# Later matrix-memory chunks: the turned keys of four heads weighted in one VectorE operation

### What does this kernel compute?

```python
def step(carry, inp):
    C, n, m = carry
    qc, kc, vc, ic, fc = inp
    ...
    S = jnp.einsum('bhtd,bhsd->bhts', qc, kc) * W
    num = jnp.einsum('bhts,bhse->bhte', S, vc) + g[..., None] * jnp.einsum('bhtd,bhde->bhte', qc, C)
    den = S.sum(-1) + g * jnp.einsum('bhtd,bhd->bht', qc, n)
    h = num / jnp.maximum(jnp.abs(den), jnp.exp(-m_t))[..., None]
    ...
    wk = jnp.exp(a - m_new[..., None])
    gC = jnp.exp(m + FL - m_new)
    C_new = gC[..., None, None] * C + jnp.einsum('bhs,bhsd,bhse->bhde', wk, kc, vc)
    n_new = gC[..., None] * n + jnp.einsum('bhs,bhsd->bhd', wk, kc)
```

### What was edited?

For the chunks of steps 5 to 8 the keys are weighted on DVE instead of ACT. One operation multiplies the four heads' turned keys in PSUM by the four weight columns, each broadcast along its row. It stands between the multiplication of the scores (`weigh`) and the carry of the states. ACT keeps the sample tile and the chunks of steps 1 to 4.

```diff
@@ act_mlstm
             for n in range(CK):
                 if n + 1 < CK:
                     weights(n + 1)
-                    keys(n + 1)
+                    if n < MH:
+                        keys(n + 1)
                 take_outputs(n)
@@ dve_mlstm
+            def keys(n):
+
+                c = ORD[n]
+                dve.wait_ge(k_ps, n + 1)
+                dve.wait_ge(wt_done, n + 1)
+                dve.wait_ge(u_ps, 2 * (n - 2))
+                dve.tensor_tensor(kw[:, n % 2], PS[1].rearrange("p (h n) -> p h n", h=MH),
+                                  wt[:, :, (c + 1) * P - 1:(c + 1) * P].to_broadcast([P, MH, P]), ALU.mult).then_inc(kw_done, 1)
@@ dve_mlstm
             for n in range(CK):
                 if n + 1 < CK:
                     weigh(n + 1)
+                if MH <= n < CK - 1:
+                    keys(n + 1)
                 if n < MH:
                     take_arguments(spread_no(0, n, 1), n, 1)
```

### What did one profiled run look like?

One profiled execution on the slowest core, in us unless ns is written; L12 is line 12 of the kernel. 1 busy time (PEld: TensorE's weight loads), 2 busy tenths in 40 slices (PEclk: granted clock), 3 DMA queues, 4 the chain that ended last, 5 costly groups with the idle time before them and its releaser, 6 DMA issues.

```text
span 1654.7 us, 27424 instructions
## 1 busy us (share of the span) xinstructions
PE 1569.4 (95%) x10749; PEld 1460.6 (88%) x10749; DVE 777.9 (47%) x1675; ACT 466.9 (28%) x948; POOL 425.1 (26%) x393
## 2 busy tenths in 40 slices
PE   6989999999998997889999999999999999999983
PEld 6986799999996765587889999999999999999983
DVE  2006599999934663553553323313233232332347
ACT  3336523222134564362342121111201112011013
POOL 3520154421210001334583221222112221222104
PEclk8999999999999999899999999999999999999997
DMA  5210131223216004434203101111111101110002
GB/s 166 62 55 22 61 98 38 68 63 104 78 66 247 27 27 134 132 101 139 77 13 90 52 26 52 51 52 46 32 52 51 52 26 51 51 51 26 26 1 105
DMA packets 117453, 110.67 MB, mean 67 GB/s; under 512 B 16170, under 2 KB 102190, under 8 KB 117330
## 3 DMA queue, kind: packets, MB, share of 16 engines
q1 hardware_dynamic: 117330, 108.90, 21.2%
HBM read 88.82 MB, written 19.95 MB: 66 GB/s over the span
## 4 chain that ended last, share of the span: by engine, by line
PE 53%; DVE 2%; issue 1%; ACT 0%; DVEq 0%
PE bank L1757 31%; PE bank L1735 15%; PE bank L1538 6%; DVE y_tm L1969 1%; DVE stats L1944 1%; PE bank L1678 0%; DVE y_tm L1972 0%; PE bank L1901 0%; DVE y_acc L1743 0%; PE bank L1138 0%; PE bank L1141 0%; ACT y_tm L1919 0%; PE bank L1124 0%; DVE moments L1950 0%; DVE moments L1961 0%
## 5 line engine op out<-in xcount | busy, mean ns | idle before, releaser
L1757 PE MATMUL bank<-x_split,gate_up_split 128*128 128x352 f32 x3168 | 511.1, 323 | 2.7 <-issue 1.6
L1757 PEld LDWEIGHTS bank<-x_split,gate_up_split 128*128 128x128 f32 x3168 | 507.5, 188 | 3.7 <-issue 2.1
L2223 PE MATMUL bank<-w_split,xT_split 128*128 128x256 f32 (+1 forms) x2160 | 275.6, 286 | 8.7 <-POOL w_split L2429 8.3
L2223 PEld LDWEIGHTS bank<-w_split,xT_split 128*128 128x128 f32 (+1 forms) x2160 | 260.7, 182 | 14.8 <-issue 9.4
L1735 PE MATMUL bank<-hidden_split,weight_split 128*128 128x352 f32 x1584 | 258.7, 324 | 9.0 <-DVE y_acc L1743 7.0
L1735 PEld LDWEIGHTS bank<-hidden_split,weight_split 128*128 128x128 f32 x1584 | 255.6, 189 | 10.2 <-DVE y_acc L1743 7.8
L1828 DVE TENSOR_TENSOR hidden<-silu,bank 128x352 f32<-128x352 f32 x66 | 34.4, 522 | 413.3 <-ACT silu L1798 413.2
L1863 POOL TENSOR_TENSOR gate_up_split<-gate_up,gate_up_split 128x2048 fp32r<-128x2048 f32 x22 | 104.3, 4740 | 378.4 <-ACT gate_up_split L1790 378.4
L1743 DVE TENSOR_TENSOR y_acc<-y_acc,bank 128x352 f32<-128x352 f32 x264 | 137.3, 521 | 109.0 <-PE bank L1735 107.7
L2521 DVE TENSOR_SCALAR_CACHE_REDUCE chosen<-scores,level 128x384 uint8<-128x384 f32 (+2 forms) x198 | 174.2, 943 | 1.2
L2281 PE MATMUL bank<-xT_split,w_split 128*128 128x352 f32 x864 | 138.8, 323 | 1.2 <-ACT feature_stage L2394 1.2
(11 more groups left out here) (289 smaller groups left out, 1565.0 us busy)
## 6 DMA issues: line engine op xcount, KB each, us to landing
w_unit<-in_w_in_dram SPq DMA_DIRECT2D x16, 1024.0 KB, 5.7
gate_up<-in_w_gate_dram SPq DMA_DIRECT2D x22, 512.0 KB, 4.0
gate_up<-in_w_up_dram SPq DMA_DIRECT2D x22, 512.0 KB, 5.3
down_weight<-in_w_down_dram SPq DMA_DIRECT2D x11, 1024.0 KB, 5.1
scratch_dram<-feature_stage SPq DMA_DIRECT2D x36, 176.0 KB, 1.9
scores<-in_x_prompt_dram SPq DMA_DIRECT2D x8, 512.0 KB, 5.6
out_dram<-stage SPq DMA_DIRECT2D x32, 128.0 KB, 1.7
out_weight<-in_w_out_dram SPq DMA_DIRECT2D x16, 256.0 KB, 6.6
```

What stands on the lines that cost most here:

```text
L1757: mm = pe.matmul(PS[2 * c + w][:, 0:CH], gs[u][:, a, w, k, :], xs[:, b, k, c * CH:(c + 1) * CH], start=(k == 0 and (a, b) == PARTS[0]), st ...
L2223: mm = pe.matmul(bank[0:rows(i), 0:HALF], xs1[:, a, k, tile_cols(i)], w[:, b, k, :], start=(k == 0 and (a, b) == PARTS[0]), stop=(k == KD ...
```

### How fast was the old version?

| what | value |
|---|---|
| time, median of 3 runs (lowest to highest) | 1654.97 us (1654.67 to 1657.3) |
| the profiled execution's own time | 1657.21 us |
| its span in the trace | 1654.7 us |
| PE busy, share of the span | 1569.4 us, 95% |
| DVE busy | 777.9 us, 47% |
| ACT busy | 466.9 us, 28% |
| 710 to 716 us: busy PE, DVE, ACT; granted clock | 6.00, 3.85, 3.99 us; 1.00 |
| 722 to 728 us: busy PE, DVE, ACT; granted clock | 5.53, 2.72, 4.75 us; 1.00 |
| 728 to 734 us: busy PE, DVE, ACT; granted clock | 2.90, 3.60, 4.75 us; 0.90 |
| starts of score products on PE (L1104) | 710.34, 714.79, 719.24, 724.32 us |
| starts of weighted scores on DVE (L1334) | 705.69, 713.16, 717.84, 723.57, 730.34 us |
| starts of denominators on DVE (L1383) | 710.11, 714.80, 719.49, 725.21, 731.98 us |

### What did the forecast say?

The prediction took a loop between ACT and DVE, not the amount of work on either, to set the pace in the matrix-memory chunks. It summed 1654.97 + 2.4 (DVE operation) + 0.2 (clock) = 1657.6 us, range 1655.2 to 1660.2.

### What happened to the run time?

About level: a run takes 0.26% more time than it did.

| | before | after |
|---|---|---|
| median of 18 runs | 1654.91 us | 1659.28 us |
| ratio, with its 95% interval | | 1.0026 (1.0017 to 1.0035) |
| span of the profiled execution | 1654.7 us | 1657.3 us |
| time of that execution | 1657.21 us | 1659.17 us |
| busy DVE, ACT over the span | 777.9, 466.9 us | 781.4, 463.1 us |

The change makes the kernel slower by 0.26%, which is 4.3 us of 1654.9, with an interval of 2.8 to 5.8 us (0.17% and 0.35% of it). One of the 18 runs after it, at 3115.18 us, counts as a slow run and is left out of the ratio.

What follows compares the result with a forecast made beforehand.

Steps and rivals of the forecast that it cites:

- The pace is set by a loop over two engines: Matrix-memory chunks, about 711 to 737 us: a loop between ACT and DVE sets the pace, 4.69 us per chunk.
- What ACT is relieved of is worth nothing: Four ACT operations of 369 ns leave each chunk; ACT then idled 1.16 us until the denominators, so removal releases nothing.
- The price, +4 x 0.61 us: One DVE operation between L1334 and the carry, inside the loop four times, 0.61 us each: +2.4 us.
- the last one stays visible up to the output product: The last added operation stays visible: waits run through the carry at 730.94 into TensorE's last updates, output product following without gap.
- The term for the clock, 0.2 us: TensorE's waits grow, and its clock, already 0.90 in 728 to 734 us, may cost 0.2 us more.
- larger chance, 0.61: Whole time: within 0.2% 0.61, slower by over 0.2% 0.35, faster by over 0.2% 0.04.
- The way in which the time could have stayed the same: Added operation's wait and start-up overlap L1334, and denominators really wait for TensorE's outputs, not the carry: time stays 1655.0 us.

### Why was the prediction right in its mechanism, and a little low?

In what follows a step is one chunk's turn: DVE weights the scores, carries the states and takes the denominators, ACT scales the outputs by these and makes the next chunk's weights. The stretch is the time from step 3's denominators to the first matmul of the output product, 26.84 us before and 29.82 us with the change. The change slowed the kernel because its DVE operation stands inside a loop between DVE and ACT that sets the pace of the last steps: 0.60 us in each of four steps, 2.41 of the 2.98 us by which the stretch grew.

**The pace is set by a loop over two engines: right, and this is the main cause.** The prediction said that in the later chunks DVE's carry and denominators, then ACT's scaled outputs and the weights of the next chunk, then DVE's weighted scores follow each other, and that one more DVE operation ahead of the carry is paid in full. With the change the distance between denominators grew from 4.69 to 5.29 us. With that DVE operation alone added, its result unused and the keys still made by ACT, it also grew to 5.29 us; with the operation done three times, to 6.47 us. With it moved behind the denominators, the distance was 4.69 us again, at the same amount of work on DVE. So the four DVE operations, 0.60 us each inside the loop, cost 2.41 us, and neither the amount of work on DVE, nor the lateness of the keys, nor ACT explains this part.

**What ACT is relieved of is worth nothing: right.** The prediction said that taking the four operations off ACT releases nothing, since ACT waits behind them for the denominators. It idled 1.16 us before its scaled outputs and idles 2.99 us now. With three of the four ACT operations taken away and nothing put on DVE, the stretch took 26.83 us against 26.84 us.

**The price, +4 x 0.61 us: right.** The prediction took it from the distance at which another operation starts behind one of the same form. Four steps grew by 0.61, 0.60, 0.60 and 0.60 us (in the third, 0.89 us in all, the rest has another source). The prediction also said that the last one stays visible up to the output product. It did: in the chain of waits the new operation stands at 729.71 us directly ahead of the carry that releases TensorE's last updates.

**The term for the clock, 0.2 us: near in size by luck, wrong in mechanism.** The prediction took TensorE's waits to grow and these longer waits to make it slower, without a working for the 0.2 us. The part from the last denominators to the output product did grow, from 4.97 to 5.25 us, 0.28 us more, but not for that reason. The tables by stage, before and then after (length, busy PE, PEld, DVE, ACT, POOL; granted clock, DMA share, GB/s), show the same spell at 0.50 at another place:

```profile
732.00:733.00 1.00, 0.89 (x8) 0.70 (x6) 0.93 (x5) 0.36 (x2) 0.57 (x1) 0.90 0.00 0
733.00:734.00 1.00, 0.64 (x3) 0.67 (x4) 1.00 (x5) 1.00 (x5) 0.00 (x0) 0.50 0.00 0
734.00:735.00 1.00, 1.00 (x7) 1.00 (x7) 0.15 (x1) 1.00 (x3) 0.63 (x1) 0.50 0.45 129
735.00:736.00 1.00, 1.00 (x6) 1.00 (x6) 0.00 (x0) 0.85 (x2) 1.00 (x2) 0.50 0.47 133
736.00:737.00 1.00, 1.00 (x11) 1.00 (x9) 0.17 (x2) 0.00 (x0) 1.00 (x2) 0.89 0.00 0
```

```profile
732.00:733.00 1.00, 0.53 (x5) 0.37 (x4) 1.00 (x4) 1.00 (x4) 0.00 (x0) 1.00 0.00 0
733.00:734.00 1.00, 1.00 (x7) 1.00 (x6) 0.51 (x2) 1.00 (x3) 0.26 (x1) 0.55 0.23 66
734.00:735.00 1.00, 1.00 (x7) 1.00 (x6) 0.00 (x0) 1.00 (x3) 1.00 (x2) 0.50 0.46 131
735.00:736.00 1.00, 1.00 (x7) 1.00 (x6) 0.00 (x0) 0.21 (x1) 1.00 (x2) 0.50 0.23 66
736.00:737.00 1.00, 1.00 (x7) 0.96 (x6) 0.64 (x4) 0.14 (x1) 1.00 (x2) 0.74 0.00 0
```

What is missing to a clock of 1.00 sums to 0.10 + 0.50 + 0.50 + 0.50 + 0.11 = 1.71 us before and 0.45 + 0.50 + 0.50 + 0.26 = 1.71 us after. But before, TensorE waited 0.36 us of the second line (busy 0.64 us), and those waits cost no work; after, the waiting lies in the line ahead at full clock, and TensorE is busy throughout the spell.

The other traces bear this out. Before the change TensorE does the last chunk's updates in 1.20 us, waits 0.47 us, does its outputs and goes on to the product. By an estimate from the granted clock in windows of 0.5 us, the spell began 1.1 us after the start of these updates before the change and with the ACT operations taken away, and the last part was 4.97 us in both. It began 1.7 to 2.1 us after it, behind that wait, with the change, with its DVE operation alone, and with three of the operations moved, and the last part was 5.25, 5.23 and 5.24 us. With the operation tripled it began 0.3 us after it, and the last part was 4.57 us. Nor does the length of the wait ahead of the updates order them: 2.63 us before, 3.24 us with the change, but 1.46 us with three operations moved, which paid 0.27 us all the same, and 4.42 us with the operation tripled, which gained 0.40 us. So the clock's price goes by the place of the spell. What sets its beginning was not tried.

**What the sum left out.** The prediction had nothing else in its sum. In step 5 ACT took up its scaled outputs 0.55 us after the reciprocal's start instead of 0.27 us, +0.28 us. It appears in each of the four kernels in which ACT has no key operation in that step (the change, the operation three times, and both kernels with it moved behind the denominators) and in none of the three others, among them the one where a single key operation was left to ACT. Its cause, and why it comes only in step 5, stays open. Together: 2.41 + 0.28 + 0.28 = 2.97 us, which accounts for the measured 2.98 us of the stretch. The forecast added 2.6 us.

**What stays open.** The whole kernel lost 4.3 us with an interval of 2.8 to 5.8 us, and the stretch accounts for 2.98 us of it, near the lower end. The profiled run after the change also had a spell at half clock 850 us later in the feed-forward stage; so did the kernel with all four operations moved, while the two kernels with the operation added or tripled at the change's place did not. With the operation tripled the whole time rose by 7.0 us (4.6 to 9.1 us) and the stretch by 7.02 us. So a further cost elsewhere isn't shown, and isn't ruled out.

The forecast was 1657.6 us and the measured time is 1659.28 us, inside the range of 1655.2 to 1660.2 us. The prediction gave its larger chance, 0.61, to a change within 0.2%; measured are 0.26%, and the interval of 0.17% to 0.35% reaches to both sides of that line.

**The way in which the time could have stayed the same** was, by the prediction, that the operation hides behind the one ahead of it and that the denominators wait for TensorE anyway. It did not occur: the carry started 0.60 us later in every step, and the denominators followed it at the usual distance (1.03 us, 716.33 to 717.36).

### What carries over to other kernels?

Where two engines wait for each other in turn, both look idle (here ACT had 1.16 us and DVE 1.80 us of waiting in a step of 4.69 us), and what moving work from one to the other costs depends first on whether it stands inside the loop at its new place. Look for a place behind the operation that the partner waits for: there the same DVE operation cost nothing in an ordinary step (4.69 us, as before the change). Look at the last turn separately, since it has nothing behind it to hide in: with the operation behind the denominators the keys of the last chunk came later, and the part to the output product grew by 2.30 us, 1.53 us of it because TensorE's updates started later and 0.77 us because they and what follows ran at half clock.

### What did the runs show of the hardware?

TensorE's clock, told by these traces: around the last chunk's updates, which TensorE took up after a wait of 1.5 to 4.4 us, a spell at 0.50 came in all seven profiled runs, and what it cost depended on what TensorE did in it. What was missing to a clock of 1.00 in it summed to 1.71 us before and after the change, to as much in four of the five other runs (by windows of 0.5 us), and to twice that (0.36 + 6 x 0.50 + 0.05 = 3.41 us) in the run where the operation stood behind the denominators and the last keys came late. The Trainium skill ("TensorE: Matmul & The Clock Gate", section "What's actually happening") says that the gate knows two levels, 1.2 and 2.4 GHz, and sets them by how busy the engine has been; the traces agree, with 0.50 or 1.00 in every window of the two tables above except those in which it switches.

Two DVE operations of 128x512 in a row start 0.60 us apart though each is recorded with 0.68 to 0.69 us: with the operation done three times they start at 719.38, 719.98 and 720.58 us. The price of one more is the distance of the starts, not the duration.
